# Reordered router stage, two extra places for gate matrices and a rearranged tail in a fused two-block kernel

**Profile.** How to read it: one execution, slowest core, us unless ns; L and a number is a source line. 1 busy time by engine, 2 the same in 40 slices (tenths; PEclk the granted TensorE clock), 3 DMA queues, 4 the chain that set the end, 5 groups by cost and what they waited for, 6 DMA issues and landing times.

```text
span 1210.1 us, 22102 instructions
## 1 busy us (share of the span) xinstructions
PE 1067.8 (88%) x9564; PEld 906.8 (75%) x9564; DVE 474.6 (39%) x707; ACT 474.2 (39%) x637; POOL 463.1 (38%) x106
## 2 busy tenths in 40 slices
PE   6999999999999898999879999999999476666664
PEld 6899888998989787999769889988888443333332
DVE  2052331010155584532447787984332711111113
ACT  5454356355476543123343433446542321111112
POOL 4878758878841217002234453345732000000000
PEclk9999999999999999999899998998999587887787
DMA  9755555655635420002058887786527189999992
GB/s 356 230 173 196 181 160 174 204 178 179 202 105 175 140 88 3 4 4 72 3 225 289 317 326 258 282 318 207 173 83 300 69 329 422 420 421 422 421 421 94
DMA packets 99128, 260.92 MB, mean 216 GB/s; under 512 B 6368, under 2 KB 61024, under 8 KB 83184
## 3 DMA queue, kind: packets, MB, share of 16 engines
q1 hardware_dynamic: 93728, 249.78, 56.2%
q10 hardware_dynamic: 5328, 10.09, 2.4%
HBM read 258.80 MB, written 1.05 MB: 215 GB/s over the span
## 4 chain that ended last, share of the span: by engine, by line
PE 61%; DMA 14%; issue 13%; POOL 5%; DVE 4%; ACT 2%; SPq 1%; POOLq 0%; DVEq 0%; ACTq 0%
PE ps L1842 13%; PE ps L1843 13%; PE ps L1844 13%; DMA w_e<-in_w_expert_down 10%; POOL wlo L557 5%; DMA w_e<-in_w_expert_up 3%; PE ps L2594 2%; PE ps L2567 2%; PE ps L2183 2%; PE ps L2192 2%; PE ps L1914 2%; PE ps L2196 1%; SPq L513 1%; DMA raw<-in_sgu_w_in 1%; PE ps L2522 1%
## 5 line engine op out<-in xcount | busy, mean ns | idle before, releaser
L557 POOL TENSOR_TENSOR wlo<-raw,whi 128x2048 fp32r<-128x2048 f32 x93 | 440.3, 4747 | 415.9 <-ACT whi L608 409.4
L1842 PE MATMUL ps<-Hh,whi 128*128 128x256 f32 x832 | 240.8, 289 | 10.5 <-DVE wlo L1177 4.3
L608 ACT ACTIVATE whi<-raw 128x2048 fp32r<-128x2048 f32 x116 | 220.3, 1911 | 55.2 <-DMA raw<-in_ffn_w 30.0
L1843 PE MATMUL ps<-Hl,whi 128*128 128x256 f32 x832 | 238.8, 287 | 0.0
L1844 PE MATMUL ps<-Hh,wlo 128*128 128x256 f32 x832 | 238.5, 287 | 0.0
L1842 PEld LDWEIGHTS ps<-Hh,whi 128*128 128x128 f32 x832 | 163.1, 196 | 14.8 <-POOL wlo L557 7.7
L1843 PEld LDWEIGHTS ps<-Hl,whi 128*128 128x128 f32 x832 | 163.0, 196 | 0.7 <-issue 0.2
L1844 PEld LDWEIGHTS ps<-Hh,wlo 128*128 128x128 f32 x832 | 163.1, 196 | 0.0
L2567 PE MATMUL ps<-w_e,arena 128*32 128x256 f32 x1024 | 87.1, 515 | 61.8 <-DMA w_e<-in_w_expert_gate 32.5
L2567 PEld LDWEIGHTS ps<-w_e,arena 128*32 128x32 f32 x1024 | 41.4, 146 | 105.6 <-issue 36.2
L1842 PE MATMUL ps<-whi,Fh 128*128 128x512 f32 x256 | 99.8, 390 | 0.0
(11 more groups left out here) (382 smaller groups left out, 1750.1 us busy)
## 6 DMA issues: line engine op xcount, KB each, us to landing
raw<-in_ffn_w SPq DMA_DIRECT2D x64, 1024.0 KB, 5.6
w_e<-in_w_expert_gate SPq DMA_DIRECT2D x32, 1024.0 KB, 17.8
w_e<-in_w_expert_up SPq DMA_DIRECT2D x32, 1024.0 KB, 18.6
w_e<-in_w_expert_down SPq DMA_DIRECT2D x32, 1024.0 KB, 20.6
arena<-in_w_ada SPq DMA_DIRECT2D x24, 1024.0 KB, 10.0
raw<-in_sgu_w_in SPq DMA_DIRECT2D x16, 1024.0 KB, 6.7
raw<-in_rwkv_w_rkv SPq DMA_DIRECT2D x12, 1024.0 KB, 5.1
raw<-in_sgu_w_out SPq DMA_DIRECT2D x8, 1024.0 KB, 4.9
```

The costliest lines, as they stand in the source:

```text
L557: pool.tensor_tensor(wlo[n % RING][:, :], raw[n % RING][:, :], whi[n % RING][:, :].bitcast(F32), ALU.subtract).then_inc(lo_done, 1)
L608: act.activation(whi[n % RING][:, :], raw[n % RING][:, :], ACT.Copy).then_inc(hi_done, 1)
L1842: pe.matmul(o, sh, mh, start=start, stop=False, skip_group_check=True)
L1843: pe.matmul(o, sh, ml, start=False, stop=False, skip_group_check=True)
```

**Starting point.**

- median of 3 runs: 1209.11 us (1208.51 to 1211.01)
- the profiled execution's own time: 1211.91 us
- its span in the trace: 1210.1 us
- busy share of the span, PE / DVE / ACT / POOL: 88% / 39% / 39% / 38%
- last matrices of w_out used to one-hot matrix ready: 923.6 to 961.7 us
- experts, from the first gate matmul: 969.2 us on

**Task.**

```python
def reference(x, ...):
    x = first_block(x, ...)     # spatial gating mixer, feed-forward, RWKV-7 mixer, feed-forward
    return second_block(x, ...)

def second_block(x, c, ...):
    c_act = jax.nn.silu(c)
    mod = jnp.matmul(c_act, w_ada[l]) + b_ada[l]
    sh_m, sc_m, gt_m, sh_f, sc_f, gt_f = jnp.split(mod, 6, axis=-1)
    h = modulate(rmsnorm(x, norm_mix_g[l]), sh_m, sc_m)
    proj = jnp.matmul(h, w_in[l])                  # q, k, v, f_logit, u
    log_f = jax.nn.log_sigmoid(f_logit + b_fgate[l])
    ...                                            # forgetting attention, multiscale pool
    mix = jnp.matmul(jnp.concatenate([attn_out, pool_out], axis=-1), w_out[l])
    x = x + gt_m[:, None, :] * mix
    h = modulate(rmsnorm(x, norm_ffn_g[l]), sh_f, sc_f)
    ffn = hierarchical_moe(h, ...)
    x = x + gt_f[:, None, :] * ffn
    return rmsnorm(x, norm_final_g)

def hierarchical_moe(h, ...):      # 256 tokens, 4 groups x 8 experts, 1024 -> 256 -> 1024
    lg = jnp.matmul(h, w_rg) + b_rg
    top_p, top_g = lax.top_k(jax.nn.softmax(lg, axis=-1), 1)
    ...                                            # top-2 experts of the chosen group, softmax weights
    for g in range(4):
        a = jnp.einsum('td,edf->tef', h, w_gate[g])
        b = jnp.einsum('td,edf->tef', h, w_up[g])
        act = jax.nn.silu(a) * b * comb[:, g, :, None]
        y = y + jnp.einsum('tef,efd->td', act, w_down[g])
```

**Patch.**

- **Router stage.** The norm's transposes are issued in another order (four of the first token tile, then, after both tiles are ready, the rest), the router's matmuls start on each pair of finished feature tiles, the two copies of X that the gather reads are kept in X's own order, and the weights of the two experts are computed after the first one-hot matrix and not before the slots. That one-hot matrix is written straight from the slots.
- **Idle matmuls** on zeros are put in at six places on TensorE's queue (8 before norms 3 and 5, 16 and 8 around the RWKV output, 16 behind the router, 20 behind the prefix sum, of which some also open the accumulators).
- **Gate matrices.** Of each step's four gate matrices the first two now have two places each, used in turn, and are requested a step earlier.
- **Expert step and tail.** The output is scaled by slot weight and gate gt_f in PSUM by half; the gate is no longer applied at the end. The value that tells whether further steps are needed is read ahead of the loop on TensorE, ScalarE and VectorE, and a square root ahead of the last norm brings its table in.
- **Forget gate's weights** are split at the end of the second feed-forward layer and not at its beginning.

```diff
+gate_ahead = [[w_e[0][0][:, :], slot(7)], [w_e[1][0][:, :], slot(1)]]
...
+def by_feature(x, t, k):
+
+    return x[:, t, :].rearrange("p (j k) -> p k j", k=KT)[:, k, :]
...
-    def four_loads(v, free):
-
-        sp.wait_ge(sem("expert_gate_mm"), free)
-        for b in range(FOUR):
+    def gate_part_ahead(b, step, v):
+
+        sp.dma_start(gate_ahead[b][step % 2].rearrange("p (o n) -> p o n", o=1),
+                     w_expert[0][:, bass.ds(v, 1), :]).then_inc(sem(f"w_ahead{step % 2}"), 16)
+
+    def four_loads(step, v, after_next=None):
+
+        sp.wait_ge(sem("expert_gate_mm"), step)
+        if step == EXPERTS // FOUR:
+            for b in range(2):
+                gate_part_ahead(b, step, v[b])
+        for b in range(2, FOUR):
             expert_part(0, b, v[b])
-        sp.wait_ge(sem("gate_up_mm"), free)
+        if after_next is not None:
+            for b in range(2):
+                gate_part_ahead(b, step + 1, after_next[b])
+        sp.wait_ge(sem("gate_up_mm"), step)
         for b in range(FOUR):
             expert_part(1, b, v[b])
-        sp.wait_ge(sem("down_mm"), free)
+        sp.wait_ge(sem("down_mm"), 2 * step)
         for b in range(FOUR):
             expert_part(2, b, v[b])
...
+    sp.wait_ge(sem("pool_mm"), 4)
+    gate_part_ahead(0, 1, FOUR)
...
+            if j == 0 and b < 2:
+                gate_part_ahead(b, 0, b)
+            else:
+                expert_part(j, b, b)
+    sp.wait_ge(sem("position_mm"), 1)
+    gate_part_ahead(1, 1, FOUR + 1)
+    last = EXPERTS // FOUR - 1
+    for step in range(1, last + 1):
+        four_loads(step, range(FOUR * step, FOUR * step + FOUR),
+                   range(FOUR * step + FOUR, FOUR * step + FOUR + 2) if step < last else None)
...
-            act.wait_ge(sem("small_in"), 48)
-            act.wait_ge(sem("wf_low"), 1)
-            for odd in range(2):
-                act.activation(wf_part(0, odd), w_f, ACT.Copy).then_inc(sem("c_sigmoid"), 1)
-            act.activation(scr[:, 100:101], eps, ACT.Sqrt)
...
+            act.wait_ge(sem("small_in"), 48)
+            act.wait_ge(sem("wf_low"), 1)
+            for odd in range(2):
+                act.activation(wf_part(0, odd), w_f, ACT.Copy).then_inc(sem("c_sigmoid"), 1)
+            act.activation(scr[:, 100:101], eps, ACT.Sqrt)
...
-            act.activation(tiles(XhT[:, t, :]), by_rows(t), ACT.Copy, scale=rstd[:, t:t + 1]
+            act.activation(XhT[:, t, :], Xv[:, t, :], ACT.Copy, scale=rstd[:, t:t + 1]
...
                     act.activation(e_silu, ps[:, 6, 0:DE].rearrange("p (f k) -> p k f", k=2), ACT.Silu
                                    ).then_inc(sem("e_silu"), 1)
-                    act.wait_ge(sem("gather_mm"), i * 8 + (4 * q + 2 * pr + 5))
-                    copy_picked(1 - q, 2 * pr, 7)
+                    for odd in range(2):
+                        act.wait_ge(sem("gather_mm"), i * 8 + (4 * q + 2 * pr + 5 + odd))
+                        copy_picked(1 - q, 2 * pr + odd, 7)
                     act.wait_ge(sem("scatter_copied"), i * 2 + (q + 1))
-                    act.wait_ge(sem("down_mm"), i * 4 + (m + 1))
                     for half in range(2):
-                        ins = act.activation(Yh[:, 512 * half:512 * (half + 1)], ps[:, 4 + half, :], ACT.Copy,
-                                             scale=wslot[:, q, pr:pr + 1])
-                    ins.then_inc(sem("Y_hi"), 1)
-                    act.wait_ge(sem("gather_mm"), i * 8 + (4 * q + 2 * pr + 6))
-                    copy_picked(1 - q, 2 * pr + 1, 7)
+                        act.wait_ge(sem("Y_scaled"), i * 8 + (2 * m + half + 1))
+                        act.activation(Yh[:, 512 * half:512 * (half + 1)], ps[:, 4 + half, :], ACT.Copy
+                                       ).then_inc(sem("Y_hi"), 1)
+        act.wait_ge(sem("moe_index"), 1)
+        more = act.value_load(moe_index[0:1, EXTRA:EXTRA + 1], min_val=0, max_val=EXTRA)
         with act.Fori(0, EXPERTS // 16) as i:
             two_octs(i)
-        act.wait_ge(sem("moe_index"), 1)
-        more = act.value_load(moe_index[0:1, EXTRA:EXTRA + 1], min_val=0, max_val=EXTRA)
         with act.If(more > 0):
             with act.Fori(EXPERTS // 16, (EXPERTS + EXTRA) // 16) as i:
                 two_octs(i)
+        act.activation(scr[:, 100:101], eps, ACT.Sqrt)
         squares("g", 6)
...
-            dve.tensor_copy(wf_both[:, :], zeros_bf[:, 0:1].to_broadcast([P, 2 * KT * FR])).then_inc(sem("wf_low"), 1)
-            dve.wait_ge(sem("wf_low"), 1)
-            for odd in range(2):
-                dve.wait_ge(sem("c_sigmoid"), 2 + odd)
-                dve.tensor_tensor(wf_part(1, odd), w_f, wf_part(0, odd).bitcast(F32), ALU.subtract
-                                  ).then_inc(sem("wf_low"), 1)
...
+            dve.tensor_copy(wf_both[:, :], zeros_bf[:, 0:1].to_broadcast([P, 2 * KT * FR])).then_inc(sem("wf_low"), 1)
             step(6, 1)
+            dve.wait_ge(sem("wf_low"), 1)
+            for odd in range(2):
+                dve.wait_ge(sem("c_sigmoid"), 2 + odd)
+                dve.tensor_tensor(wf_part(1, odd), w_f, wf_part(0, odd).bitcast(F32), ALU.subtract
+                                  ).then_inc(sem("wf_low"), 1)
             step(7, 1, True)
...
-        dve.wait_ge(sem("ro_exp"), 1)
-        do(dve.tensor_reduce(top, gexp, AX.X, ALU.add))
-        settle()
-        do(dve.reciprocal(top, top))
-        dve.wait_ge(sem("ro_exp"), 2)
-        do(dve.tensor_scalar(w1, e2, 1.0, None, ALU.add))
-        settle()
-        do(dve.reciprocal(w1, w1))
-        settle()
-        step(w1, w1, top, ALU.mult)
-        step(w2, w1, e2, ALU.mult)
...
         for dst, one in ((sel1, one1), (sel2, one2)):
             dst4 = dst.rearrange("p t (g e) -> p t g e", g=NG)
-            do(dve.tensor_copy(dst4, gone.unsqueeze(3).to_broadcast([P, TT, NG, NE])))
-            settle()
-            do(dve.tensor_tensor(dst4, dst4, one.unsqueeze(2).to_broadcast([P, TT, NG, NE]), ALU.mult))
+            do(dve.tensor_tensor(dst4, gone.unsqueeze(3).to_broadcast([P, TT, NG, NE]),
+                                 one.unsqueeze(2).to_broadcast([P, TT, NG, NE]), ALU.mult))
         settle()
         dve.tensor_tensor(chosen, sel1, sel2, ALU.add).then_inc(sem("chosen"), 1)
...
-            do(dve.scalar_tensor_tensor(tiles(XlT[:, t, :]), by_rows(t), rstd[:, t:t + 1],
-                                        tiles(XhT[:, t, :].bitcast(F32)),
+            do(dve.scalar_tensor_tensor(XlT[:, t, :], Xv[:, t, :], rstd[:, t:t + 1], XhT[:, t, :].bitcast(F32),
                                         ALU.mult, ALU.subtract))
...
+        for t in range(TT):
+            do(dve.tensor_scalar(G12[:, 1, t, :], iota, slots12[:, 1, t:t + 1], None, ALU.is_equal))
+        settle()
+        for t in range(TT):
+            ins = dve.scalar_tensor_tensor(GrT[0][:, t, :], iota, slots12[:, 0, t:t + 1], G12[:, 1, t, :],
+                                           ALU.is_equal, ALU.add)
+            if t < TT - 1:
+                do(ins)
+        ins.then_inc(sem("one_hot"), 1)
+
+        dve.wait_ge(sem("ro_exp"), 1)
+        do(dve.tensor_reduce(top, gexp, AX.X, ALU.add))
+        settle()
+        do(dve.reciprocal(top, top))
+        dve.wait_ge(sem("ro_exp"), 2)
+        do(dve.tensor_scalar(w1, e2, 1.0, None, ALU.add))
+        settle()
+        do(dve.reciprocal(w1, w1))
+        settle()
+        step(w1, w1, top, ALU.mult)
+        step(w2, w1, e2, ALU.mult)
+        settle()
+        dve.wait_ge(sem("one_hot"), 1)
...
-        dve.tensor_scalar(Grs[0][:, :], Gw[0], 0.0, None, ALU.is_gt).then_inc(sem("one_hot"), 1)
...
-                    dve.wait_ge(sem("Y_hi"), i * 4 + (m + 1))
                     for half in range(2):
                         h = slice(512 * half, 512 * (half + 1))
-                        ins = dve.scalar_tensor_tensor(Yl[:, h], ps[:, 4 + half, :], wslot[:, q, pr:pr + 1],
-                                                       Yh[:, h].bitcast(F32), ALU.mult, ALU.subtract)
+                        dve.wait_ge(sem("down_mm"), i * 8 + (2 * m + half + 1))
+                        dve.scalar_tensor_tensor(ps[:, 4 + half, :], ps[:, 4 + half, :], wslot[:, q, pr:pr + 1],
+                                                 gates[:, 1, h], ALU.mult, ALU.mult).then_inc(sem("Y_scaled"), 1)
+                    for half in range(2):
+                        h = slice(512 * half, 512 * (half + 1))
+                        dve.wait_ge(sem("Y_hi"), i * 8 + (2 * m + half + 1))
+                        ins = dve.tensor_tensor(Yl[:, h], ps[:, 4 + half, :], Yh[:, h].bitcast(F32), ALU.subtract)
                     ins.then_inc(sem("Y_lo"), 1)
...
         settle()
+        dve.wait_ge(sem("moe_index"), 1)
+        more = dve.value_load(moe_index[0:1, EXTRA:EXTRA + 1], min_val=0, max_val=EXTRA)
         with dve.Fori(0, EXPERTS // 16) as i:
             two_octs(i)
-        dve.wait_ge(sem("moe_index"), 1)
```

(129 more changed lines are left out.)

**Effect.** Run time went down by 1.4%.

| | before | after |
|---|---|---|
| median | 1210.06 us (4 runs, 1208.51 to 1211.06) | 1194.24 us (4 runs, 1192.31 to 1195.87) |
| profiled execution, span | 1210.1 us | 1191.5 us |

The ratio is 0.9859, with a 95% interval of 0.9839 to 0.9880: 15.8 us less by the medians, 18.6 us less between the two profiled executions. The forecast was 1187 us, 22 us less than the 1209.11 us known then.

A forecast was written before the change was run, and what follows sets the result against it. The prediction took DMA transfers to bound the expert steps; gains of 9 (start), 5 (matrices left), 5 (tail) and 3 us (elsewhere) summed to 22 us, so 1187 us, between 1179 and 1197 in 8 of 10 cases.

The forecast's parts named there:

- the start of the experts: From the router stage to the first expert step: the first step starts sooner, net about 9 us.
- the expert steps: Expert matrices: two of the 84 travel while the DMA engines are idle, 2 x 2.49 = 5 us.
- the tail: Last chain: 2.5 us from the read of the value, 2.5 us from work leaving; about 5 us.
- The transfers bound the expert steps: Expert steps: sixteen DMA engines full at 421 GB/s, TensorE busy 69 of 100 us; 84 matrices take 209 us.
- the last transfer still ends the last step: Last expert step: the end moves with start, matrices left and tail; scaling in PSUM adds nothing much; no separate size.
- the wait for the index: Before the first gate matmul: TensorE waits for the index, about 7 us plus the read, eating the faster gather's gain.
- the router's matmuls overlap the copies of the transposed X: Router stage: with the new order and a warm clock the router overlaps the copies, 7 to 8 us.
- 3 + 1 us: Router stage: contiguous copies and eleven small steps out of the way, about 3 us; simpler one-hot matrix, 1 us.
- The gather: Ahead of the first gate matmul, 7.5 us before: a faster gather, its gain eaten by TensorE's wait for the index.
- Elsewhere: Norms and start of the second feed-forward layer: idle matmuls, transposes' order and moved forget gate weights may bring 3 us.
- The danger named: Expert steps: longer steps request transfers too late, 4 us idle in each of seven, 28 us, ending at about 1215 us.

**Why the prediction was right, and where its terms were wrong.**

The direction and the range (1179 to 1197 us) held; 22 us were forecast, 15.8 measured by the medians and 18.6 between the profiled executions. The main cause of the gain is threefold, in the traces of these two executions. The experts' first gate matmul comes 6.0 us sooner after the third mixer. Two matrices of 84 are already there, which brings the last up matmuls 5.0 us nearer to it (201.52 in place of 206.48 us), and a longer last step on TensorE gives 2.9 of that back. The tail is 8.1 us shorter, 4.6 of them the gap before the last scatter, in which TensorE read the number of further steps and took a branch. Another 2.4 us come from ahead of the third mixer's end.

That the sum came near the forecast is in part luck: the start of the experts was forecast 3 us too large and the expert steps 2.9, the tail 3.1 us too small.

- **The transfers bound the expert steps.** Right. The DMA share was 1.01 at 421 GB/s before and after. With the extra two places taken away the last up matmuls started 206.46 us after the first gate matmul, as in the kernel before (206.48), and with them 201.52: 4.9 us, where 2 x 2.49 = 5 us had been forecast. The whole stretch to the last down matmuls grew by 6.0 us in that run, but the last microsecond was a lower granted clock in its last up matmuls (6.38 us at 0.56, against 5.35 us at 0.68).
- **But it took for granted that the last transfer still ends the last step.** That step failed. In the kernel before, the last down matmuls waited for their transfer and started 9.99 us after the last up matmuls; in the changed kernel the DMA engines moved nothing from 1171.5 us until these matmuls started at 1175.2, 12.88 us after the last up matmuls. These 12.9 us were TensorE's own: 5.35 of up matmuls, 1.9 of scatter, gathers of 1.94 and 2.30 us with a wait of 1.1 us for a copy between them. With the second gather behind the down matmuls again it was 10.00 us. The prediction had looked at a longer step as a danger to the requests and found none, rightly, but it did not look at the last one, where nothing queued hides it. Two causes are in it, and either one taken away shortened it: the second gather moved ahead of the down matmuls (2.9 us), and each gather took 1.9 to 2.3 us for 8 matmuls where it took 0.95 (1.4 us shorter with the copies of X back in the order of features, although the up matmuls were slower there). The clock plays a part too: in two kernels with the same code there it took 12.88 us with up matmuls of 5.35 us, and 11.20 with up matmuls of 3.66 us at a granted clock of 1.00.
- **The start of the experts, 9 us forecast, 6.0 measured.** The forecast was about 11 us up to the one-hot matrix, less some 2 us for the wait for the index. The term that failed is the first one, that the router's matmuls overlap the copies of the transposed X for 7 to 8 us. From the residual add to the logits the time went from 20.09 to 17.78 us, 2.3 us. The copies wait for the transposes, and TensorE's queue holds the router's matmuls behind all 32 of these, so only the last copies were overlapped (1.1 us); the router's matmuls were 1.2 us shorter. The transposes read X as strided weights, elements 32 bytes apart, and took 7.91 and 7.88 us for 32, at a granted clock of 0.67 in their first 5.1 us before and 1.00 after. The transposes of the first feed-forward layer's norm, whose weights are not strided, took 3.84 us at 1.00, and those of the third mixer's norm 5.87 us at 0.63. From the logits to the first gather matmul 17.32 became 13.16 us, 4.2 us, as forecast (3 + 1 us). The wait for the index cost 0.5 us (7.92 in place of 7.47 us from the first gather to the first gate matmul), not 2.
- **The gather was not faster but slower**, 7.99 us for 32 matmuls where it took 6.6 before, at a lower clock. The prediction priced the contiguous copies as pure gain; the stride went over to TensorE's weight loads. The mean load took 338 ns by the profile and 203 ns with the copies in the order of features. It cost next to nothing at the start, since the wait for the index, which the prediction named, ends at the same time: 6.5 us after the first gather matmul the index is written and 1.45 us later the first gate matmul starts. Taking away either limit alone left 7.91 us; with both away, and the second gather moved too, it was 5.46, the gather's own time at a granted clock of 0.50 in its first 3.1 us.
  The Trainium skill, page SBUF — State Buffer, section "Door 1: The DMA port swizzle", says that SBUF is read in lines of 16 bytes and that consecutive accesses to the same line run at full bandwidth, while crossing to a new line has a penalty. The case agrees: elements 32 bytes apart never share a line, and 8 gather matmuls took 1.9 to 2.3 us with them and 0.95 to 1.2 us without. No run here tried another stride, so the 16 bytes themselves are not shown.
- **The tail, 5 us forecast, 8.1 measured.** The prediction gave 2.5 of the 4.61 us of the gap to the read of the number of further steps and left the rest in, "though the branch stays". That step failed: the whole gap went, and the scatter starts 0.04 us after the outputs. The branch stayed in the code but not on the chain, because the change also puts TensorE's wait for the last outputs behind it, so that the branch is taken while these are computed. With read, branch and wait in the old order the gap was 4.3 us again, of which the load of the value took 0.49 us, and the tail was 5.1 us longer, as the scatter behind the gap also ran at a granted clock of 0.50. No run had the read in front and the wait ahead of the branch, so how the gap divides between the two stays open. The other 3 us of the tail (24.43 us before, 21.37 with the old order put back) are the gate multiplications, the zero matmuls and the table load that left the last chain, forecast at 2.5; none of these was put back alone.
- **Elsewhere, 3 us forecast, 2.4 measured in this pair of executions**, which is a stretch 3.6 us shorter after the RWKV mixer and 1.2 us lost ahead of it, where the change touches only the order of the norms' transposes. Of the 3.6 us, 0.5 lie ahead of the first matmul of the second feed-forward layer and 3.1 behind it (302.70 us to the third mixer's residual add before, 299.60 after). The forget gate's weights no longer stop the start of that layer: before, ScalarE waited 4.45 us for a small transfer of theirs, VectorE behind it split the first weight piece only at 629.67, and TensorE stood still for 4.28 us for it; after, it is split at 625.43, and that wait is gone. These are the rows of the kernel before, by timeline:

```profile
628.84 0.51 ACT L698 ACTIVATE wf<-arena 128x128 fp32r<-128x128 f32 x2 [4.45 <-DMA arena<-in_attention_consts]
...
629.67 2.28 DVE L1177 TENSOR_TENSOR wlo<-raw,whi 128x2048 fp32r<-128x2048 f32 x1
...
632.00 0.58 PE L1842 MATMUL ps<-Hh,whi 128*128 128x256 f32 x1 [4.28 <-DVE wlo L1177]
```

  and this is the row of the changed kernel:

```profile
625.43 2.29 DVE L1192 TENSOR_TENSOR wlo<-raw,whi 128x2048 fp32r<-128x2048 f32 x1
```

  The move was not put back alone. But without the idle matmuls and with the move the stretch behind that first matmul was 300.16 us, 2.5 less than before; with both it was 297.4 to 299.9 us in six executions. The idle matmuls worked ahead of it: without them the part from the last copy of the state products to that matmul took 39.29 us in place of 36.38, and the whole stretch 339.45 in place of 335.98. Since the kernel before did that part in 36.90 us without them, at a higher clock than the other kernel without them, they account for no more than 0.5 us of this pair's difference in that part, and one execution of each does not show what they bring on average.
- **The danger named** (extra scaling and an earlier wait lengthen a step so that requests come too late, 4 us in each of seven) did not occur: the DMA share stayed at 1.01, and the last up matmuls came sooner by just the two matrices.

What also stays open is why the stretch ahead of the last copy of the RWKV state products takes between 583.3 and 590.7 us in eight profiled executions of kernels that hardly differ there.

**What to carry to other kernels.**

Where transfers are the limit, a byte taken out of the queue pays until the compute chain behind the last landing becomes the longer one: measure the last step by itself, and leave work for a step that never comes behind its last matmuls. When a strided access is moved from one engine to another, price it there too; at the higher clock 8 gather matmuls took 1.9 us with weights at a stride of 32 bytes and 0.95 us without. A clock that differs from execution to execution can look like a part of the change (here 1 us in the last up matmuls), so cut a stretch where a transfer ends a wait before you compare. Before a limit is taken away, look for a second one that ends at the same time, and place the read of a loop-exit value, and the branch on it, ahead of the wait for the last results, where their time is hidden.

**What was not expected of the hardware.**

- Strided weight loads set the rate of 128-column matmuls at about 0.25 us each at either level of the clock: 32 transposes took 7.91 us at a granted clock that began at 0.67 and 7.88 us at 1.00, and two gather matmuls took 0.48 us at 0.50 as at 1.00. Without the stride two gather matmuls took 0.43 us at 0.50 and 0.24 us at 1.00, so the stride costs little at the lower clock and doubles the time at the higher one. In the router stage the granted clock was 0.98 with the idle matmuls and 0.50 without, and the time differed by 0.3 us.
- A read of a value into TensorE's registers and a branch on it, behind the last outputs, left TensorE without work for 4.3 us, with 0.49 us of it the load; with both ahead of the wait for these outputs the scatter starts 0.04 us after them.
